# Gated DeltaNet heads on eight cores: the next head's triangular factors formed between two merges, head outputs kept in DRAM

### What is the reference?

```python
qkv = jax.nn.silu(centred_conv(proj[..., :3 * DN_WIDTH], conv_w))     # 5 taps
q, k = l2_normalize(q) * DN_HEAD_DIM ** -0.5, l2_normalize(k)
# per chunk of one head and direction
A = jnp.where(strict, jnp.einsum('bhncd,bhnsd->bhncs', kb, kc) * decay, 0.0)
sol = lax.linalg.triangular_solve(A, rhs, left_side=True, lower=True, unit_diagonal=True)
def step(state, xs):
    v_new = u_i - w_i @ state
    out = qd_i @ state + qk_i @ v_new
    state = state * jnp.exp(gl_i) + kd_i.T @ v_new
# both directions together
o = o_fwd + o_bwd
o = o * lax.rsqrt(jnp.mean(o * o, axis=-1, keepdims=True) + EPS) * out_norm_w
o = o.reshape(B, S, DN_WIDTH) * jax.nn.silu(z)
return o @ w_out
```

### What does the change do?

- `token_factors` and `make_low` of the next head move from behind the last addition to between the second and the third round. To that end ScalarE takes the z tile out at the start of the head, and takes the keys out after the two SiLUs; TensorE turns the keys after the first round and forms the key products between the products of the second.
- `lanes` and `ltmp` get room of their own instead of lying in `xm`.
- The output of a head is normalized and gated at the end of its own steps (`output_rms`, `finish`, `turn_outputs`, `gate_outputs`), no longer in the merging of the next head, and is turned in `o_bank`.
- Outputs lie in a ring of two; the first six go to DRAM one by one and come back in one transfer, into the room of `decay`, ahead of the output projection.

```diff
...
 O_STEPS = 6
+SPILLED = DH - 2
 NK = 7
...
         x1_rows = nc.dram_tensor("x1_rows", (P, KD, OWN), F32, kind="Internal").ap()
+        head_rows = nc.dram_tensor("head_rows", (P, SPILLED, OWN), F32, kind="Internal").ap()
         blocks = nc.dram_tensor("blocks", (NB, NU, BLK, BLK), F32, kind="Internal").ap()
...
         heads0 = used[0]
-        heads_by_slot = take(DH, OWN)
-        assert used[0] <= ARENA
-
-
-        def head_out(h):
-            return heads_by_slot[:, (h + 1) % DH, :]
...
         o_dir = take(DIRS, IN_CH, P)
-        assert used[0] <= heads0 + OWN
+        lanes = take(BLK, BLK)
+        ltmp = take(BLK * BLK // 4)
+        head_ring = take(2, OWN)
+        assert used[0] <= ARENA
         o_own = rhs
...
         qkm = take(IN_CH, P)
-        used[0] = inv_t0 + NU * P
-        lanes = take(BLK, BLK)
-        ltmp = take(BLK * BLK // 4)
-        assert used[0] <= b_end
+        heads_again = decay.rearrange("p u t -> p (u t)")[:, 0:SPILLED * OWN].rearrange("p (h t) -> p h t", t=OWN)
+
+
+        def head_out(h):
+            return heads_again[:, h, :] if h < SPILLED else head_ring[:, h % 2, :]
         used[0] = gt0
...
         gated = sem("gated")
+        heads_spilled = sem("heads_spilled")
+        heads_back = sem("heads_back")
         own_step = sem("own_step")
...
                 pe.wait_ge(proj_evicted[half], B0 + 3 * (h + 1) + EV_FREE)
-                if half == 0 and h > 1:
-                    pe.wait_ge(gated, h - 1 + HEAD_FREE)
                 for c in range(4):
...
             def turn_outputs(h):
-                pe.wait_ge(proj_evicted[0], B0 + 3 * (min(h + 2, DH - 1) + 1) + EV_FREE)
                 pe.wait_ge(oscaled, h + 1)
                 for c in range(OWN_CH):
-                    mm = pe.transpose(psum[0 if h + 1 < DH else 5][:, c * P:(c + 1) * P], o_own[:, c, :], ident[:, :])
+                    mm = pe.transpose(o_bank[:, c * P:(c + 1) * P], o_own[:, c, :], ident[:, :])
                 mm.then_inc(oh_turned, 1)
...
                     if h and g == 1:
-                        pe.wait_ge(osq_step, (h - 1) * O_STEPS + 1)
+                        pe.wait_ge(gated, h + HEAD_FREE)
                     if g > 1:
...
                         carry(g + 2)
-                    if h and g == 1:
-                        turn_outputs(h - 1)
-                if more:
-                    turn_keys(h + 1, 0)
-                second_rows(0)
-                if more:
-                    turn_keys(h + 1, 1)
-                second_rows(1)
+                    if more and g == 1:
+                        for half in range(2):
+                            turn_keys(h + 1, half)
+                for half in range(2):
+                    second_rows(half)
+                    if more:
+                        key_products(h + 1, half)
                 for g in range(UNIT_GROUPS):
...
                         second_rows(g + 2)
-                    if more and g == 1:
-                        for half in range(2):
-                            key_products(h + 1, half)
...
                     end_of_front(h + 1, more > 1)
-                else:
-                    turn_outputs(h)
+                turn_outputs(h)
...
                 dve.wait_ge(token_step, h * TOKEN_STEPS + 3)
+                if h:
+                    dve.wait_ge(carry_made, h * UNIT_GROUPS)
                 for c in range(4 * half, 4 * half + 4):
...
                     add_rows(g, first_made, 4, first_out)
-                    if g == 0:
-                        if h:
-                            finish(h - 1)
-                        if h and more:
-                            convolve(h + 1, 1)
-                    if g == 1 and h:
-                        gate_outputs(h - 1)
+                    if g == 0 and h and more:
+                        convolve(h + 1, 1)
                 for g in range(2):
...
                 if more:
+                    token_factors(h + 1)
+                    for half in range(2):
+                        make_low(h + 1, half)
                     convolve(h + 1, 2, 0, 2)
...
                         convolve(h + 1, 2, 2, 2)
-                    elif more and g == 1:
-                        token_factors(h + 1)
-                if more:
-                    for half in range(2):
-                        make_low(h + 1, half)
...
                     rest_of_front(h + 1)
+                finish(h)
                 if more > 1:
-                    convolve(h + 2, 0)
-                if not more:
-                    finish(h)
-                    gate_outputs(h)
+                    convolve(h + 2, 0, 0, 2)
+                gate_outputs(h)
+                if more > 1:
+                    convolve(h + 2, 0, 2, 3)
...
                 dve.wait_ge(oh_turned, h + 1)
-                dve.scalar_tensor_tensor(out=head_out(h), in0=psum[0 if h + 1 < DH else 5][:, 0:OWN],
+                if h > 1:
+                    dve.wait_ge(heads_spilled, (h - 1) * 16)
+                dve.scalar_tensor_tensor(out=head_ring[:, h % 2, :], in0=o_bank[:, 0:OWN],
                                          scalar=onorm[:, 0:1], in1=z_silu[:, h % 2, :], op0=ALU.mult,
...
                 token_roots(h)
+                if h:
+                    output_rms(h - 1)
                 act.wait_ge(token_step, (h + 1) * TOKEN_STEPS)
...
                     split(B0 + 4 * (h + 2) + 1, 1)
+                    take_raw(3, 1, h + 1)
                 for g in range(UNIT_GROUPS):
...
                     take_group(g, carry_made, 2, xm, carry_out)
-                    if g == 1 and h:
-                        output_rms(h - 1)
                     if g == 1 and more:
...
                 if more:
-                    take_raw(3, 1, h + 1)
-                    take_keys(h + 1, 0)
                     silu(h + 1, 1)
                     square_q(h + 1)
-                if more:
-                    take_keys(h + 1, 1)
+                    for half in range(2):
+                        take_keys(h + 1, half)
                     decays(h + 1, 0, NU if h == 0 else IN_UNITS)
...
                 act.wait_ge(gated, k + (1 + HEAD_FREE))
+                if k < SPILLED:
+                    act.wait_ge(heads_back, 16)
                 act.activation(h_hi[:, k, 0:OWN], head_out(k), ACT.Copy).then_inc(h_hi_done, 1)
...
                     load_rows(h + 1, 0)
+                if h > 1:
+                    sp.wait_ge(gated, h - 1 + HEAD_FREE)
+                    sp.dma_start(head_rows[:, h - 2, :], head_ring[:, h % 2, :]).then_inc(heads_spilled, 16)
                 if h + 2 <= DH:
...
                 head(DH - 2, 1)
+                sp.wait_ge(heads_spilled, SPILLED * 16)
+                sp.wait_ge(qkt_back, DH)
+                sp.wait_ge(qkm_done, DH)
+                sp.dma_start(heads_again, head_rows).then_inc(heads_back, 16)
                 sp.wait_ge(osq_step, DH * O_STEPS)
```

### What does the profiler show before the change?

The page is one execution under the profiler, slowest core; times in us unless marked ns, Lnnn a source line. Parts: engine busy times, 40 slices in busy tenths (PEclk is TensorE's granted clock), DMA queues, the critical chain, the costliest instruction groups (busy, mean ns, idle before and its releaser), DMA issues. The chain is left out here.

```text
span 1505.1 us, 19117 instructions; the slowest of 8 cores (1492.0 to 1505.1 us)
## 1 busy us (share of the span) xinstructions
PE 1288.0 (86%) x7127; PEld 1104.5 (73%) x7127; DVE 875.0 (58%) x1692; ACT 594.8 (40%) x1397; POOL 333.6 (22%) x196
## 2 busy tenths in 40 slices
PE   3999999999999999985887688796979787886776
PEld 1788888888888888874756577686867676776655
DVE  5432355225522552246676968788687879687733
ACT  4344334443343334341335344435352534443312
POOL 1311112111211121104324322222131313122103
PEclk9999999999999999996989889798989899897778
DMA  7502201211011210114113121302121212120002
GB/s 203 83 29 71 58 29 42 58 47 53 29 45 58 56 42 33 39 44 140 53 52 85 44 67 40 60 29 53 32 67 32 67 31 57 29 63 29 11 28 85
DMA packets 75140, 81.78 MB, mean 54 GB/s; under 512 B 30848, under 2 KB 59656, under 8 KB 74792
## 3 DMA queue, kind: packets, MB, share of 16 engines
q1 hardware_dynamic: 75048, 80.55, 20.5%
HBM read 70.31 MB, written 10.22 MB: 54 GB/s over the span
## 5 line engine op out<-in xcount | busy, mean ns | idle before, releaser
L2072 POOL TENSOR_TENSOR w_lo<-w_raw,w_hi 128x1024 fp32r<-128x1024 f32 (+1 forms) x88 | 211.2, 2401 | 805.4 <-ACT w_hi L1713 805.4
L555 PE MATMUL bank<-h_hi,w_hi 128*128 128x512 f32 x672 | 275.8, 410 | 5.5 <-POOL w_lo L2072 5.5
L555 PE MATMUL bank<-h_hi,w_lo 128*128 128x512 f32 x672 | 265.4, 395 | 0.0
L555 PE MATMUL bank<-h_lo,w_hi 128*128 128x512 f32 x672 | 264.2, 393 | 0.0
L1167 DVE SCALAR_TENSOR_TENSOR arena<-bank,arena 128x384 f32<-128x384 f32 (+2 forms) x96 | 51.7, 538 | 250.7 <-PE bank L626 250.4
L555 PEld LDWEIGHTS bank<-h_hi,w_hi 128*128 128x128 f32 x672 | 127.9, 190 | 29.2 <-issue 6.2
L555 PEld LDWEIGHTS bank<-h_hi,w_lo 128*128 128x128 f32 x672 | 127.4, 190 | 28.3
L555 PEld LDWEIGHTS bank<-h_lo,w_hi 128*128 128x128 f32 x672 | 128.1, 191 | 22.9
L1392 DVE SCALAR_TENSOR_TENSOR arena<-arena,conv_w 128x1024 f32<-128x1024 f32 (+1 forms) x96 | 126.7, 1320 | 2.9
L1467 DVE TENSOR_TENSOR arena<-arena 48x30 f32<-48x30 f32 (+14 forms) x240 | 114.9, 479 | 9.0 <-DMA arena<-blocks 2.2
L1713 ACT ACTIVATE w_hi<-w_raw 128x1024 fp32r<-128x1024 f32 (+1 forms) x88 | 89.6, 1021 | 76.8 <-PE bank L555 43.5
(11 more groups left out here) (238 smaller groups left out, 2442.0 us busy)
## 6 DMA issues: line engine op xcount, KB each, us to landing
w_raw<-d_wA SPq DMA_DIRECT2D x40, 512.0 KB, 4.0
w_raw<-d_wB SPq DMA_DIRECT2D x40, 512.0 KB, 4.0
arena<-d_xT SPq DMA_DIRECT2D x16, 512.0 KB, 9.0
arena<-gate_rows SPq DMA_DIRECT2D x24, 256.0 KB, 6.0
arena<-xch SPq DMA_DIRECT2D x8, 528.0 KB, 4.5
xch<-arena SPq DMA_DIRECT2D x4, 528.0 KB, 6.1
xch<-arena SPq DMA_DIRECT2D x8, 264.0 KB, 4.8
arena<-bias_copies SPq DMA_DIRECT2D x16, 128.0 KB, 8.0
```

Source lines behind the costliest of these rows:

```text
L555: mm = pe.matmul(ps_proj[n][:, :], wt, ht, start=(r == 0), stop=(r == per - 1))
L2072: pool.tensor_tensor(w_lo[:, b, 0:n], w_raw[:, b, 0:n], w_hi[:, b, 0:n].bitcast(F32), ALU.subtract).then_inc(w_lo_done, 1)
```

### What were the times without the change?

| engine | busy, us | share of the span |
|---|---|---|
| TensorE, products | 1288.0 | 86% |
| TensorE, weight loads | 1104.5 | 73% |
| VectorE | 875.0 | 58% |
| ScalarE | 594.8 | 40% |
| GpSimd | 333.6 | 22% |

### What happened to the run time?

Slower: a run takes 1.8% more time than it did.

The changed kernel takes 1535.9 us (median of 9 runs) against 1509.3 us of the kernel before in the same session: the ratio is 1.0183, with a 95% interval of 1.0171 to 1.0195. It is 26.6 us slower. A time given here is the median of all runs of a kernel, slow ones with a lower granted clock among them, while a ratio compares fast runs alone, so the two need not divide out. The profiled execution took 1535.9 us; its span on the slowest core, core 5, is 1534.1 us (1528.7 to 1534.1 us over the cores).

What follows compares the result with a forecast made beforehand. A head of about 81 us: 33 us of merging bound by VectorE and its waits, 48 us of steps bound by TensorE's projections. First projection 2.5 us later, times seven heads, adds 17 us: 1526 us, within 1498 to 1542.

Steps and rivals of the forecast that it cites:

- the most likely class: Whole kernel: a change within 2%, given a chance of 0.79, against 0.04 for faster and 0.17 for slower.
- VectorE's waiting for the products of the second round: Merging: waits of 2.38 and 1.87 us, together 4.25 us in a head, were to go away.
- a new wait of VectorE for the decays: Merging: `make_low` needs the decays, which ScalarE reaches only behind the SiLU of q; `make_low` starts near 1043.0.
- The chain on ScalarE from the SiLU of q to the last of these decays: Merging, ScalarE: SiLU, keys, their squares, table load and decays were to take 7.8 us.
- the start of this chain: Merging: the convolution of q was to end 0.4 us later, with hand-overs costing 0.2 us.
- finishing a head's output only moves within the same stretch of VectorE's time: VectorE: finishing a head's output was to move within the same stretch; no size was given.
- The work of VectorE between `make_low` and step 0: End of the merging: convolution of v and last additions, without the token factors, were estimated at 7 us.
- the products of step 0: TensorE, ahead of the first projection: 1.9 us, with the earlier wait of 1.22 us gone.
- the first projection: TensorE, behind step 0: was to start 2.5 us later in each of seven heads, 17 us in all.
- the steps keep their length: Step phase, about 48 us a head: order on every engine kept, so length was to stay the same.
- The strongest way to the other side: Merging: decays ready at `make_low`, 4.25 us really saved, first projection 2.4 us earlier, kernel about 1492 us.
- The spill of the head outputs: Transfers to DRAM: the spilled outputs were to be small transfers off the path; no size was given.

### Why was the prediction right in direction and too small in size?

The prediction was 1526 us, within 1498 to 1542; measured were 1535.9 us, 26.6 us above the kernel before where 17 were forecast. The range held, and so did the most likely class, a change within 2 per cent.

The main cause of the loss is the place of `make_low`, which forms the next head's triangular factors: it now stands on VectorE ahead of the last additions of the merging, which step 0 needs. With only this and its token factors put back, the kernel took 1.0048 times the kernel before (1.0002 to 1.0094) instead of 1.0183. The second cause is the z take-out, the copy of the gate's input out of PSUM with its SiLU, which ScalarE does at the head of the merging: with it alone moved back the ratio was 1.0100 (1.0069 to 1.0132), and with both moved back 1.0002 (0.9955 to 1.0049). Alone the two recover 1.35 and 0.83 per cent, together 2.2 where 1.8 was lost; the intervals leave open whether they simply add up.

- The prediction claimed that VectorE's waiting for the products of the second round, 4.25 us in the head that it read, would go away. That failed. Over seven heads the waits for the first and second rounds were 27.1 us before and 47.9 us after, on core 5. The second round's part fell only from 24.5 to 17.5 us, as its second product still stands behind a key product on TensorE; and 30.4 us of waiting for the first round came up, against 2.6.
- It forecast a new wait of VectorE for the decays, which `make_low` needs and ScalarE makes late. This came: 1.85 us in one head, 13.9 us over the seven. The chain on ScalarE from the SiLU of q to the last of these decays was given 7.8 us and took 7.65 us (1130.84 to 1138.49). But removing this wait alone gave no gain that could be told from nothing: with ScalarE making the decays first, from head 1 on, it fell by 11.1 us and the wait for the second round rose by 11.8, and the ratio was 1.0179 (1.0134 to 1.0224).
- The largest mis-sized term of the sum is the start of this chain. The prediction let the convolution of q, behind which the chain begins, end 0.4 us later; it ended 2.4 us later (21.4 us into the head instead of 19.0), and `make_low` started 1.7 us later than the sum had it. The z take-out got no term: it waits for the gated output of the head before, then loads its table for 1.28 us and takes 0.39 us, all ahead of the copies out of PSUM that release TensorE's first round. With the z take-out alone moved back, the convolution of q ended 19.6 us into the head. The prediction also held that finishing a head's output only moves within the same stretch of VectorE's time. But the gate (`gate_outputs`), for which ScalarE thus waits, now stands behind the first two taps of the convolution of k, and the second of these took 3.48 us where others take 1.28.
- The Trainium skill, in "SBUF — State Buffer", section "SBUF: two separate sides", calls the port pair of VectorE and GpSimd an exclusive lock: an operation of VectorE with two inputs in SBUF fully blocks while one of GpSimd that reads SBUF holds it. The trace agrees, as far as rough spans of GpSimd let one see: its weight split is shown from 1115.45 to 1117.82, and that slow tap, which starts at 1115.43, ended at 1118.91, 1.1 us after the split.
- The work of VectorE between `make_low` and step 0 was estimated at 7 us and took 7.1 us (1141.77 to 1148.85). The second mis-sized term is the products of step 0, given 1.9 us until the first projection: they took 2.55 us (1148.85 to 1151.40). TensorE had waited 6.18 us before the last products of the merging and 1.70 us before step 0, and the granted clock was 0.50 from 1145.1 to 1151.7, its lower level of 1.2 GHz. With `make_low` put back, step 0 ran as slowly, but `make_low` ran beside it.
- Together the first projection came 4.9 us later into the head instead of 2.5: 1.7 us more from the start of `make_low`, 0.65 us more from step 0. The prediction let the steps keep their length, and this was off the other way: from the first projection to the next head's `sum_outputs` they took 43.25 us instead of 44.34. TensorE reached its upper clock sooner there: in the second four microseconds behind the start of the projection the granted clock was 0.77 before and 1.00 after. With 243 and 244 products it was busy 1.6 us less, at a mean clock of 0.96 instead of 0.94; the windows have, in order, their ends, their length, busy us and count of TensorE's products, weight loads, VectorE, ScalarE and GpSimd, then granted clock, DMA share and GB/s, for the kernel before and the changed one:

```profile
1052.60:1096.90 44.30, 42.79 (x244) 36.75 (x244) 31.83 (x84) 15.84 (x34) 11.53 (x10) 0.94 0.15 40
```

```profile
1151.80:1194.50 42.70, 41.21 (x243) 35.42 (x243) 31.58 (x80) 15.84 (x34) 9.35 (x9) 0.96 0.09 26
```

- So this head is 85.2 us long instead of 81.5, and seven times the difference of 3.8 is about 26.5 us, against 26.6 measured. That closeness is partly luck. On the same two cores the seven heads lost 2.9 to 5.8 us each, 28.8 together, and the two spans differ by 29.0. It was also in the forecast's favour that two of its errors offset each other: the missing 2.35 us of delay and the 1.1 us by which the steps became shorter.
- The strongest way to the other side was that VectorE finds the decays ready and 2.4 us a head are gained. When the decays were made ready, no gain was seen. With TensorE's order as it is, that way was not open, because keys and decays come from one ScalarE, and TensorE's second round waits behind the keys. Whether it opens with the key products behind the whole second round was not tried.

How `make_low` in its new place splits into less overlap with step 0 (15.9 us of new waits there over seven heads) and waiting for ScalarE ahead of it was not taken apart further. Nor was any run made to test the account by the clock of why the steps are shorter.

### What carries over to other kernels?

Work that sits behind the last item that the next stage needs can be covered by that stage; pull it ahead of that item and it is on the path, along with every input that it has to wait for. Here 3.2 us of such work a head was pulled ahead, and putting it back with its token factors won 1.35 per cent, an estimated 2.9 us a head over seven heads. Before moving it, list who feeds it on each engine in program order: here the z take-out, the keys and the decays share one ScalarE, and making one of them earlier made another later. A sum of waits on one line is no gain to be had: with one wait taken away, look whether the next in order takes the same time.

### What did the runs show of the hardware?

TensorE ran the first products of the merging at half clock, and longer than before. Windows of one head of the changed kernel, from TensorE's first wait on (the ends and the length of the window, busy us and count of TensorE's products, weight loads, VectorE, ScalarE and GpSimd, then granted clock, DMA share, GB/s):

```profile
1109.50:1113.30 3.80, 0.12 (x2) 0.00 (x0) 3.63 (x10) 1.41 (x7) 0.00 (x0) 1.00 0.28 62
1113.40:1118.10 4.70, 4.70 (x26) 4.48 (x26) 4.53 (x5) 3.52 (x8) 2.37 (x1) 0.64 0.45 84
1118.20:1121.50 3.30, 0.00 (x0) 0.00 (x0) 3.26 (x4) 2.12 (x4) 0.00 (x0) 0.87 0.61 77
1121.60:1127.50 5.90, 5.90 (x28) 5.90 (x29) 1.50 (x2) 2.97 (x5) 3.58 (x3) 0.50 0.25 91
1127.60:1138.50 10.90, 9.80 (x88) 9.61 (x87) 6.09 (x15) 8.29 (x31) 0.79 (x1) 1.00 0.18 48
```

TensorE stands for 3.8 us, works for 4.7 at a mean clock of 0.64, stands again for 3.3 us, and then has 0.50, the lower level of 1.2 GHz, for 5.9 us of unbroken work, before it is back at 1.00 (2.4 GHz). The second standstill is the one that the z take-out brought in. The 16 products behind it (the first round, L892) took 3.62 us. With only the z take-out moved back, TensorE has the first standstill but waits only 0.60 us in place of the second, and they took 1.95 us at a clock of 1.00:

```profile
1113.49 1.95 PE L892 MATMUL bank<-arena 128*128 128x128 f32 x16
```

So the 16 products behind the second standstill took 1.7 us more. With only `make_low` put back, which leaves that wait in, they took 2.98 us.

A table load took 1.28 us on ScalarE each time. The Trainium skill, in "ScalarE: Activation LUTs", section "What ACT_TABLE_LOAD costs", gives about 1283 ns for the load and about 1380 ns for a drain; the trace agrees on the load, and here the take-out that followed started 1.30 us after it (1119.37 to 1120.67), with no drain to be seen between them.

The spill of the head outputs has no cost that these runs could tell: six transfers of 128 KB land in a median of 5.0 us, the one of 768 KB back in 5.9 us, and with the two moves undone the kernel that spills runs at 1.0002 (0.9955 to 1.0049) of the one that does not.
